# Two prompt tiles' expert output from picked rows, gathered by GpSimd and added by VectorE

## The diff under test

Prompt tiles 0 and 1 (`PICKY`) leave the dense path: no gates are spread for them, and their columns are gone from the output matmuls. Their hidden values are stored in an array of their own in DRAM. For each of the 128 picks of a token, GpSimd gathers the activation (one element a partition) and the row of V (1024 values a partition, 128 partitions) by indirect DMA; the rows go through a ring of four slots. VectorE multiplies row by weight and adds it to `own_acc`, one instruction for a tile and a pick, 256 in all, spread between the sums of output groups 6 to 29 (`rows_due`). The PSUM ring has seven banks in place of six, except in the last group. Semaphores whose work is over are used a second time, and tiles are placed anew. Of 1088 tokens, 832 (`TD`) stay dense.

```diff
@@ -40,14 +40,21 @@
 PICK = 5
 PICKED = SELECT0 + PICK * (NT + 1)
 GATE0 = PICKED + 2
-QUADS = T // 4
+PICKY = 2
+SP_T = 128 * PICKY
+DSEQ, TD = SEQ - SP_T, T - SP_T
+DT = NT + 1 - PICKY
+QUADS = TD // 4
+ROWS = 4
+FIRST_ROWS = 6
 GATE1 = GATE0 + QUADS // 4
 HALF = 16
 QUAD = 4
 TURN = GATE1 + 3
 NQUAD = PK // QUAD
-OGRP = 2 * (NT + 1)
-O_BANKS = 6
+OGRP = 2 * DT
+O_BANKS = 7
+LAST_BANKS = 6
 
 C_ID, C_FLIP, C_TRIL, C_BD, C_IOTA, C_OH, C_MASK, C_ROW = 0, 128, 256, 384, 448, 576, 960, 1344
 C_W = C_ROW + SAMPLE
...
@@ -64,7 +71,8 @@
 
     toep_d = nc.dram_tensor("toeplitz_rows", [NH, TOEP], F32).ap()
     x3_d = nc.dram_tensor("x_before_peer", [T, D], F32).ap()
-    hid_d = nc.dram_tensor("hidden_after_gelu", [PK, 128, T], F32).ap()
+    hid_d = nc.dram_tensor("hidden_after_gelu", [PK, 128, TD], F32).ap()
+    hid_own = nc.dram_tensor("hidden_of_own_tokens", [PK * 128 * SP_T, 1], F32).ap()
     gates_d = nc.dram_tensor("gates", [QUADS // HALF, 128, PK, 4 * HALF], F32).ap()
 
 
...
@@ -201,39 +209,64 @@
     gsum = sb("gsum", [128, 2, PH])
     after_small = cursor[0]
     cursor[0] = at_v16
-    gh = sb("gh", [128, T], F32R)
+    gh = sb("gh", [128, TD], F32R)
     assert cursor[0] <= after_small
+
+    cursor[0] = base0 + 31
+    cst_at = (base0 + 31) // 32 * 32
+    cursor[0] = cst_at + 4 * C_OH
+    picked = sb("picked", [128, PICKY, 3, HK])
+    assert cursor[0] <= cst_at + 4 * C_ROW
...
     stack = sb("stack", [128, SAMPLE])
+    own_acc = sb("own_acc", [128, PICKY, D])
     assert cursor[0] <= after_g
     cursor[0] = after_g
     vh1 = sb("vh1", [128, QUAD, D], F32R)
     vl1 = sb("vl1", [128, QUAD, D], F32R)
-    w1 = sb("w1", [128, QUAD, 2 * T], F32R)
+    w1 = sb("w1", [128, QUAD, 2 * TD], F32R)
+    rows_a = sb("rows_a", [128, ROWS // 2, D])
     assert cursor[0] <= after_x
     cursor[0] = after_x
-    acc = sb("acc", [128, NT + 1, D])
-    w0b = sb("w0b", [128, 2, 2 * T], F32R)
+    acc = sb("acc", [128, DT, D])
+    rows_b = sb("rows_b", [128, ROWS // 2, D])
+    assert cursor[0] >= at_sel
+    w0b = sb("w0b", [128, 2, 2 * TD], F32R)
+    assert cursor[0] <= end
     vh, vl = (vh0, vh1), (vl0, vl1)
 
     def wboth(par, j):
 
         return w1[:, j, :] if par else (w0a, w0b)[j // 2][:, j % 2, :]
 
-    O_ORDER = [NT] + list(range(NT))
+    def row_slot(i):
+
+        return (rows_a, rows_b)[i % ROWS // 2][:, i % 2, :]
+
+    O_ORDER = [NT] + list(range(PICKY, NT))
     Y_ORDER = [0, 1, 2, 3, NT, 4, 5, 6, 7]
 
     def slot(t):
 
-        return (t + 1) % (NT + 1)
+        return 0 if t == NT else t - PICKY + 1
+
+    def whole(t):
+
+        return own_acc[:, t, :] if t < PICKY else acc[:, slot(t), :]
     cursor[0] = common
     yo = sb("yo", [128, 2, D])
     ysq = sb("ysq", [128, D])
...
@@ -1239,13 +1290,16 @@
         def picking(t, like):
             for j in range(PICK):
                 hidden_block(e, SELECT0 + t * PICK + j, SELECT0 + like * PICK + j)
-            if like >= 1:
+            if like >= PICKY + 1:
                 picks_transposed(e, t - 1, (like - 1) % 2)
 
-        picking(0, 0)
-        with e.Fori(1, NT, 4) as t:
+        for t in range(PICKY + 1):
+            picking(t, t)
+        with e.Fori(PICKY + 1, NT - 1, 4) as t:
             for k in range(4):
-                picking(t + k, 1 + k)
+                picking(t + k, PICKY + 1 + k)
+        for t in range(NT - 1, NT + 1):
+            picking(t, t)
         hidden_block(e, PICKED, PICKED)
         picks_transposed(e, NT, NT % 2)
         hidden_block(e, PICKED + 1, PICKED + 1)
@@ -1255,9 +1309,9 @@
                 hidden_block(e, GATE0 + t * 8 + j, GATE0 + j, t * 32 + j * 4)
 
         gating(0, 8)
-        with e.Fori(1, NT) as t:
+        with e.Fori(1, QUADS // 32) as t:
             gating(t, 8)
-        gating(NT, 4)
+        gating(QUADS // 32, QUADS % 32 // 4)
         for g in range(GATE1, NB):
             hidden_block(e, g, g)
...
@@ -1394,21 +1452,32 @@
...
+            ch(nc.vector.tensor_reduce(sel_of(t, s_), slots, AX.X, ALU.add))
+        if t < PICKY:
+            own_places(ch, t)
+
+    def own_places(ch, t):
+
+        block_first = i16f[:, :, :].rearrange("p a b -> p (a b)")
+        ch(nc.vector.scalar_tensor_tensor(block_first, picked[:, t, 1, :], float(PK), picked[:, t, 0, :], op0=ALU.mult, op1=ALU.add))
+        ch(nc.vector.scalar_tensor_tensor(where[:, t, 0, :], picked[:, t, 0, :], float(PK), picked[:, t, 1, :], op0=ALU.mult, op1=ALU.add))
+        ch(nc.vector.tensor_scalar(where[:, t, 1, :], block_first, float(SP_T), own_row[:, 0:1], ALU.mult, ALU.add))
+        nc.vector.sem_inc(sem("own_places"), 1)
 
     def softmaxed(e, ch, t):
         p = width(t)
-        g2 = sel[0:p, t % 2, 2, :].rearrange("p (h k) -> p h k", h=PH)
+        g2 = sel_of(t, 2).rearrange("p (h k) -> p h k", h=PH)
         e.wait_ge(sem("c_exp"), t + 1)
         ch(nc.vector.tensor_reduce(gsum[0:p, 0, :], g2, AX.X, ALU.add))
         ch(nc.vector.reciprocal(gsum[0:p, 1, :], gsum[0:p, 0, :]))
         ch(nc.vector.tensor_tensor(g2, g2, wide(gsum[0:p, 1, :], TOPK), ALU.mult))
-        e.sem_inc(sem("c_sel"), 1)
+        if t >= PICKY:
+            e.sem_inc(sem("c_sel"), 1)
 
     def h_dve(e, ch):
         e.wait_ge(sem("x3_out"), (NT + 1) * 16)
...
@@ -1464,20 +1535,21 @@
         e.wait_ge(sem("w_lo"), (qd + 1) * QUAD)
         for k in range(OGRP):
             t, h = O_ORDER[k // 2], k % 2
+            ring = LAST_BANKS if known(qd, NQUAD - 1) else O_BANKS
             if known(qd, 0) and k < O_BANKS:
                 if k == 0:
                     e.wait_ge(sem("gelu"), NB * NG)
             else:
-                e.wait_ge(sem("added"), qd * OGRP + k - O_BANKS + 1)
+                e.wait_ge(sem("added"), qd * OGRP + k - (ring if k >= ring else O_BANKS) + 1)
             c = slice(h * 512, (h + 1) * 512)
             if t == NT:
-                parts = [(wboth(par, b)[:, SEQ:SEQ + 2 * SAMPLE], v_[par][:, b, c]) for b in range(QUAD) for v_ in (vh, vl)]
+                parts = [(wboth(par, b)[:, DSEQ:DSEQ + 2 * SAMPLE], v_[par][:, b, c]) for b in range(QUAD) for v_ in (vh, vl)]
             else:
-                low = T + SAMPLE + t * 128
+                high, low = (t - PICKY) * 128, TD + SAMPLE + (t - PICKY) * 128
                 parts = [(wboth(par, b)[:, o:o + 128], v_[par][:, b, c])
-                         for b in range(QUAD) for o, v_ in ((t * 128, vh), (low, vh), (t * 128, vl))]
-            mm_sum(ps[:, k % O_BANKS, :], parts, "output")
-            if known(qd, NQUAD - 1) and k == 9:
+                         for b in range(QUAD) for o, v_ in ((high, vh), (low, vh), (high, vl))]
+            mm_sum(ps[:, k % ring, :], parts, "output")
+            if known(qd, NQUAD - 1) and k == 5:
                 sample_summed(e)
 
     def sample_summed(e):
...
@@ -1519,11 +1591,39 @@
             if t == NT:
                 e.wait_ge(sem("s_whole"), 2)
             else:
-                e.wait_ge(sem("added"), (NQUAD - 1) * OGRP + 2 * t + 4)
+                if t < PICKY:
+                    e.wait_ge(sem("row_used"), (t + 1) * HK)
+                else:
+                    e.wait_ge(sem("added"), (NQUAD - 1) * OGRP + 2 * (t - PICKY) + 4)
             need(e, "y_rstd", i)
             if i == 0:
                 e.wait_ge(sem("w_lo"), PK)
-            nc.scalar.activation(ysq[0:p, :], acc[0:p, slot(t), :], ACT.Square, accum_out=ssq[0:p, 0:1]).then_inc(sem("y_ssq"), 1)
+            nc.scalar.activation(ysq[0:p, :], whole(t)[0:p, :], ACT.Square, accum_out=ssq[0:p, 0:1]).then_inc(sem("y_ssq"), 1)
+
+    def act_fetched(e, t, c):
+
+        e.indirect_dma_start(own_act[:, t, c:c + 1], None, hid_own, bass.IndirectOffsetOnAxis(ap=where[:, t, 1, c:c + 1], axis=0),
+                             element_offset=t * 128).then_inc(sem(f"own_act_in_{t}"), 16)
+
+    def row_fetched(e, i):
+
+        t, c = divmod(i, HK)
+        need(e, "row_used", i - ROWS + 1)
+        e.indirect_dma_start(row_slot(i), None, v_w.rearrange("a b d -> (a b) d"),
+                             bass.IndirectOffsetOnAxis(ap=where[:, t, 0, c:c + 1], axis=0)).then_inc(sem(f"row_in_{i % ROWS}"), 16)
+
+    def rows_pool(e):
+        e.wait_ge(sem("own_places"), PICKY)
+        for k in range(2):
+            e.wait_ge(sem(f"hid_out_{k}"), PK // 2 * 32)
+        for i in range(ROWS):
+            row_fetched(e, i)
+        for c in range(HK):
+            act_fetched(e, 0, c)
+        for i in range(ROWS, PICKY * HK):
+            row_fetched(e, i)
+            if i - ROWS < HK:
+                act_fetched(e, 1, i - ROWS)
 
     def o_pool(e, ch):
         for i, t in enumerate(Y_ORDER):
...
@@ -1552,17 +1652,35 @@
         if qd == 0 and k in (0, 4, 12):
             part = (0, 4, 12).index(k)
             e.wait_ge(sem(f"acc_in_{part}"), 32 if part == 0 else 16)
-        nc.vector.tensor_tensor(acc[:, slot(t), c], acc[:, slot(t), c], ps[:, k % O_BANKS, :], ALU.add).then_inc(sem("added"), 1)
```

(127 more changed lines are left out.)

21 lines of the change are left out of this document (11 added, 10 removed).

## What the kernel has to compute

```python
def peer_ffn(x, g, w_q, keys, e_u, e_v):
    ...
        q = (xt @ w_q).reshape(PEER_BLOCK, PEER_HEADS, 2, PEER_HALF)
        s = jnp.einsum('thpc,hpnc->thpn', q, keys).astype(jnp.float32)
        s1, i1 = lax.top_k(s[:, :, 0], PEER_TOPK)
        s2, i2 = lax.top_k(s[:, :, 1], PEER_TOPK)
    ...
        sc, pos = lax.top_k(cand, PEER_TOPK)
        eidx = jnp.take_along_axis(cidx, pos, axis=-1)
        gate = jax.nn.softmax(sc, axis=-1)
        act = jax.nn.gelu(jnp.einsum('thkd,td->thk', e_u[eidx], xt).astype(jnp.float32))
        w = (gate * act).astype(xt.dtype)
        return jnp.einsum('thk,thkd->td', w, e_v[eidx])
```

## Where the time went without the edit

| what | before |
|---|---|
| time, median of 3 | 4182.09 us (4174.97 to 4183.16) |
| profiled execution, span | 4175.1 us |
| mean granted TensorE clock | 0.995 |
| TensorE busy | 4122.7 us, 99% |
| VectorE busy | 2402.3 us, 58% |
| ScalarE busy | 1284.5 us, 31% |
| GpSimd busy | 412.5 us, 10% |
| mean DMA rate | 116 GB/s |

### Profiler output for the unedited kernel

One profiled execution on the slowest core, in us unless ns is written; L12 is line 12 of the kernel. 1 busy time (PEld: TensorE's weight loads), 2 busy tenths in 40 slices (PEclk: granted clock), 3 DMA queues, 4 the chain that ended last, 5 costly groups with the idle time before them and its releaser, 6 DMA issues.

```text
span 4175.1 us, 56184 instructions
## 1 busy us (share of the span) xinstructions
PE 4122.7 (99%) x22038; PEld 3620.3 (87%) x22038; DVE 2402.3 (58%) x4596; ACT 1284.5 (31%) x2696; POOL 412.5 (10%) x262
## 2 busy tenths in 40 slices
PE   8999999999999999999999999999999999999999
PEld 5666577899999999999999999888888888888887
DVE  2333224215999847788887872355555555555554
ACT  2222112211222226666666663111111111111111
POOL 0000010111221221111111112000000000000000
PEclk9999899999999999999999999999999999999999
DMA  5000230111222223444333435655555555555552
GB/s 194 0 0 0 79 129 26 56 36 58 94 94 84 94 91 117 164 154 163 143 138 148 164 153 190 191 143 134 139 136 141 141 140 141 133 142 135 141 141 75
DMA packets 386592, 484.85 MB, mean 116 GB/s; under 512 B 290720, under 2 KB 308648, under 8 KB 383208
## 3 DMA queue, kind: packets, MB, share of 16 engines
q1 hardware_dynamic: 383976, 411.43, 33.1%
q10 hardware_dynamic: 2448, 71.30, 4.0%
HBM read 329.78 MB, written 153.89 MB: 116 GB/s over the span
## 4 chain that ended last, share of the span: by engine, by line
PE 98%; DMA 1%; DVE 1%; ACT 0%; issue 0%; ACTq 0%; SPq 0%; DVEq 0%; POOL 0%; POOLq 0%
PE ps L337 47%; PE ps L1191 41%; PE ps L1229 3%; PE ps L1207 1%; PE ps L331 1%; DMA xres<-x 1%; PE ps L409 0%; PE ps L353 0%; PE ps L966 0%; PE ps L984 0%; PE ps L435 0%; PE ps L489 0%; PE ps L959 0%; PE ps L979 0%; PE ps L487 0%; DMA toeplitz_rows<-PT 0%
## 5 line engine op out<-in xcount | busy, mean ns | idle before, releaser
L1191 PE MATMUL ps<-xh,uh 128*128 128x364 f32 (+1 forms) x3456 | 1137.5, 329 | 0.8 <-ACT hid L1322 0.8
L1191 PE MATMUL ps<-xl,uh 128*128 128x364 f32 (+1 forms) x3456 | 1136.4, 329 | 0.0
L1191 PE MATMUL ps<-xh,ul 128*128 128x364 f32 (+1 forms) x3456 | 1135.2, 328 | 0.0
L1555 DVE TENSOR_TENSOR acc<-acc,ps 128x512 f32<-128x512 f32 x576 | 392.0, 686 | 670.7 <-PE ps L337 670.7
L337 PE MATMUL ps<-vh,w 128*128 128x512 f32 x2176 | 681.5, 390 | 4.6 <-issue 4.6
L1191 PEld LDWEIGHTS ps<-xh,uh 128*128 128x128 f32 x3456 | 650.4, 188 | 4.2 <-issue 3.0
L1191 PEld LDWEIGHTS ps<-xl,uh 128*128 128x128 f32 x3456 | 650.1, 188 | 0.2 <-issue 0.2
L1191 PEld LDWEIGHTS ps<-xh,ul 128*128 128x128 f32 x3456 | 649.6, 188 | 0.0
L1349 POOL TENSOR_TENSOR ul<-ur,uh 128x1024 fp32r<-128x1024 f32 x144 | 355.1, 2466 | 1522.4 <-ACT uh L1267 1522.4
L337 PEld LDWEIGHTS ps<-vh,w 128*128 128x128 f32 x2176 | 408.9, 188 | 90.8 <-issue 5.8
L337 PE MATMUL ps<-vl,w 128*128 128x512 f32 x1152 | 449.1, 390 | 0.0
(11 more groups left out here) (239 smaller groups left out, 4654.9 us busy)
## 6 DMA issues: line engine op xcount, KB each, us to landing
hidden_after_gelu<-hid SPq DMA_DIRECT2D x128, 544.0 KB, 3.0
gates<-gs ACTq DMA_DIRECT2D x17, 4096.0 KB, 11.3
act_in<-hidden_after_gelu SPq DMA_DIRECT2D x128, 544.0 KB, 5.8
gate_in<-gates SPq DMA_DIRECT2D x128, 544.0 KB, 7.4
ur<-u_t SPq DMA_DIRECT2D x128, 512.0 KB, 4.4
vr<-v_w SPq DMA_DIRECT2D x128, 512.0 KB, 3.6
ur<-wq SPq DMA_DIRECT2D x16, 512.0 KB, 4.3
win<-w_in SPq DMA_DIRECT2D x2, 2048.0 KB, 12.8
```

The costliest lines, as they stand in the source:

```text
L1191: i = nc.tensor.matmul(ps[:, h_bank(like, k), 0:w], lhsT, rhs, start=(m == 0), stop=(m == len(parts) - 1))
L1555: nc.vector.tensor_tensor(acc[:, slot(t), c], acc[:, slot(t), c], ps[:, k % O_BANKS, :], ALU.add).then_inc(sem("added"), 1)
```

## A guess before measuring

The prediction took TensorE to bound the kernel, with VectorE becoming a second bound: 4182 - 347 - 29 = 3806 us, plus 72 us given back, about 3880 us; 8 times in 10 between 3800 and 4080 us.

## Timing with the edit

New time over old: 0.9121, so faster.

The changed kernel takes 3812.64 us (median of 4 runs, 3809.53 to 3813.07) against 4181.48 us before: 0.9121 of the time, 95% interval 0.9109 to 0.9133. The profiled execution spans 3807.7 us, against 4175.1 us before.

A forecast was written before the change was run, and what follows sets the result against it.

The forecast's parts named there:

- 1536 fewer output matmuls at 0.2257 us each, 347 us: Output stage, TensorE: a group of four experts falls from 208 to 160 matmuls; 32 groups save 10.8 us each, 347 us.
- 64 fewer quads of gates, 29 us: Gate matmuls, about 125 us of the chain: quads of tokens shrink from 272 to 208, saving 29 us more.
- A base of 3806 us if nothing else bounded: Whole kernel: 4182 - 347 - 29 = 3806 us if nothing else came to bound the output stage.
- VectorE becomes a second bound: Output groups with additions: VectorE's 36.7 us against TensorE's 36.1; about 39 us a group, 24 x 3 = 72 us given back.
- overlap of neighbours: VectorE in a group with additions: some unsized overlap of neighbours would come off its 36.7 us.
- waits between dependent additions: VectorE in a group with additions: waits between dependent additions would come on top of its 36.7 us; no size given.
- DMA comes close: Output stage: DMA, 54 to 55% busy at 140 GB/s, gets about 155 GB/s more from 512 KB per row every 3.4 us.
- GpSimd must issue a gather every 1.7 us: First half of a group's additions: GpSimd issues up to 21 gathers a group, one every 1.7 us; cost of each unknown.

## Review

### Why the prediction was right, and where a step missed

The forecast was 3880 us, faster, in a range from 3800 to 4080; measured were 3812.6 us, 67 us less than forecast and near the low end of the range.

**The main cause: TensorE bounds both of the last stages, and the change takes work from it while nearly everything it adds runs beside it.** Shown by taking the whole row path out again (no gathers, no additions): the dense work alone took 3798.6 us, so that gathers and additions together cost 14 us, against 383 us that the smaller dense work gives.

- *1536 fewer output matmuls at 0.2257 us each, 347 us.* Right: with the row path taken out, the output stage was 348.9 us shorter than before (1517.2 against 1168.3 us), and 336.9 us shorter with the rows in it. The pace of 443 matmuls in 100 us is the same before and after.
- *64 fewer quads of gates, 29 us.* Right, a little low: the hidden stage, which the gate matmuls are threaded through, got 31.8 us shorter.
- *A base of 3806 us if nothing else bounded.* 7.4 us too high, by the dense work alone at 3798.6 us. Some 3 us of that are the gates.
- *VectorE becomes a second bound; a group with additions lasts about 39 us instead of 36.1, and 72 us are given back.* This is the step that missed. The row path gives back 14 us. Two things in it were too high. First, I had summed durations: 36.7 us of VectorE in a group, over TensorE's 36.1. In the trace after, each instruction starts about 0.08 us before the noted end of the one ahead, and with some 41 instructions a group the sum by spacings is 33.5 us, 93% of 36.1; VectorE was busy 809 of the 882 us of the additions, 92%. Second, 36.7 over 36.1 is worth only 0.6 us a group, 14 us in all; the other 2.4 us of the 3 stood for waits, without a sum behind them. That the 14 us are also what was measured is chance: at 33.5 us a group VectorE is no bound, and the 14 us have other causes, told below. The run with every row added twice confirms the count: a group took 46.5 us, where spacings gave 46.3 and durations 50.3. The forecast had an overlap of neighbours in words, but set it off against waits between dependent additions that did not come: the program puts at least one sum between any two additions, and with one the next addition starts 1.79 to 1.80 us after the last, which is 1.20 + 0.60 with no wait in it. What VectorE did wait for was the gathers, 41.5 us in the stretch of the additions; for TensorE's sums it waited 31.2 us more, and that is all the room it had left.
- *DMA comes close: 155 GB/s more on top of 140.* Right as a load: about 300 GB/s and 0.96 to 0.98 busy. TensorE was not slowed by it directly: of its waits in the output stage the trace puts none down to a transfer. VectorE waited for rows 33 us in all in the stretch of the additions, and for the second tile's activations 8.7 us. That the room is small shows when the same rows are squeezed into half as many groups, with both tiles' activations gathered ahead: 4016.7 us, with VectorE waiting 89 us for rows and DMA still at 300 GB/s. Whether DMA's throughput or the ring of four slots held it there stays open.
- *GpSimd must issue a gather every 1.7 us; what one costs was not known.* The load was right, and it left GpSimd almost nothing. A gather takes 0.94 us plus 0.30 us to the next at the start of the stage. But beside the additions 59 gathers in 100 us keep GpSimd busy for 80 us, 1.36 us each, and with 0.30 us behind each it is taken for 98 of the 100 us. What lengthens them is in the last section.

Where the 14 us went, in the trace. Around 3300 us VectorE had used up tile 0's rows and stood for tile 1's activations, gathered one by one between the rows:

```profile
3290.55 1.27 DVE L1655 TENSOR_TENSOR acc<-acc,ps 128x512 f32<-128x512 f32 x2
3300.55 0.29 DVE L1664 TENSOR_TENSOR own_act<-own_act,picked 128x128 f32<-128x128 f32 x1 [8.73 <-DMA own_act<-hidden_of_own_tokens,where]
```

The program's order puts that wait there. The last activation of tile 1 is gathered behind row 131 (tile 1's fourth), and row 131 waits for the slot that tile 0's last row gives back. GpSimd was also behind: tile 0's last addition ended at 3287.55 us, and the last activation was issued at 3294.49 us. In the run that gathers both tiles' activations ahead of the ring VectorE never waited for them, though that run moved the rows as well; no run changes the order alone.

TensorE paid some 20 us after VectorE had gone on, when the work that VectorE was behind with came due. From 3300.55 us on VectorE worked almost without a pause, and at 3319 us TensorE stopped for 4.7 us, until VectorE had finished a low part of `w`:

```profile
PE ps L384 <- DVE w L1646: 5.1, 2, 4.7
```

The windows of 20 us around it:

```profile
core 0: us, PE busy (x) PEld busy (x) DVE busy (x) ACT busy (x) POOL busy (x), PEclk, DMA share, GB/s
...
3280.00:3300.00 20.00, 20.00 (x90) 16.57 (x89) 11.59 (x15) 2.92 (x3) 12.69 (x10) 1.00 0.91 280
3300.00:3320.00 20.00, 18.62 (x81) 14.76 (x79) 19.30 (x24) 3.70 (x4) 8.85 (x6) 1.00 0.73 220
3320.00:3340.00 20.00, 16.31 (x59) 13.22 (x60) 20.00 (x26) 5.55 (x6) 10.98 (x6) 0.83 1.02 332
3340.00:3360.00 20.00, 20.00 (x90) 16.53 (x90) 19.67 (x24) 2.75 (x3) 11.65 (x7) 1.00 1.04 340
```

Forty matmuls are missing from 3300 to 3340 us, 9 us: TensorE stood idle 5 us, and ran part of one window at the lower of its two clock levels (1.2 in place of 2.4 GHz), at a mean granted clock of 0.83, right after it had paused. The profiled executions with and without the row path differ by 12.0 us in the output stage, so 3 us remain, and they lie at its start, where the first gathers run together with the first experts' loads (DMA share 1.00 from 2620 to 2660 us): in the first 231 us of the stage TensorE started 982 matmuls, and 995 with the row path taken out. That part was not tried by itself. The 2 us between 12 and 14 are within what executions of one kernel differ by.

The seventh PSUM bank that comes with the change does not explain the hiding: with TensorE held to six sums ahead in place of seven the kernel took 3813.7 us.

### What to carry to other kernels

When work is put on an engine that will then be nearly full, count it by the distance from start to start in the timeline, not by the mean duration that the profile lists: at 41 instructions in 36 us the 0.08 us between the two made the difference between a bound and 7% of room. In this kernel VectorE at 92% beside TensorE at 100% cost almost nothing, with the additions spread evenly over 24 groups. With the same rows in 12 groups VectorE alone needs 46.3 us against TensorE's 36.1, the gathers held a group to 53.4 us, and the kernel took 204 us more. So a change that frees the bounding engine is worth its whole term only if every other engine still fits into the same stretch, and each has to be summed up for it: here VectorE, DMA and GpSimd all came out just below TensorE.

### What the runs showed of the hardware

- A gather on GpSimd takes 0.94 us, but longer when it is issued while VectorE runs an instruction with both inputs from SBUF. In the stretch of the additions 164 of the 380 gathers took more than 1.0 us, up to 4.57 us, and all of them ended 0.8 us after the noted end of such an instruction: of the one under which they were issued, or of a later one behind it. Issued under the first of an expert's four instructions they took 1.48 to 3.62 us. The 127 issued under a sum, which reads one input from PSUM, took 0.94 to 0.95 us. Gathers of the changed kernel:

```profile
3313.39 3.62 POOL L1612 DMA_INDIRECT rows_a<-v_w,where  x1 [0.85 <-DVE own_acc L1668]
3318.26 0.94 POOL L1612 DMA_INDIRECT rows_a<-v_w,where  x1 [1.25 <-DVE own_acc L1668]
3320.65 3.62 POOL L1612 DMA_INDIRECT rows_b<-v_w,where  x1 [1.46 <-DVE own_acc L1668]
```

  and VectorE beside them:

```profile
3313.04 1.02 DVE L1640 TENSOR_TENSOR act_in<-act_in,gate_in 128x832 f32<-128x832 f32 x1
3313.98 1.22 DVE L1642 TENSOR_TENSOR vl<-vr,vh 128x1024 fp32r<-128x1024 f32 x1
3315.11 0.22 DVE L1645 TENSOR_TENSOR w<-act_in,w 128x64 fp32r<-128x64 f32 x1
3315.25 0.95 DVE L1646 TENSOR_TENSOR w<-act_in,w 128x768 fp32r<-128x768 f32 x1
3316.12 0.68 DVE L1655 TENSOR_TENSOR acc<-acc,ps 128x512 f32<-128x512 f32 x1
```

  The four read both inputs from SBUF; the sum behind them reads one from PSUM. The first gather ends at 3317.01 us, 0.81 us after the noted end of the fourth and 0.89 us after the start of the sum. A gather, too, reads its places (`where`) from SBUF. The Trainium skill (SBUF — State Buffer, section "SBUF: two separate sides") says that a VectorE instruction with two SBUF inputs and a GpSimd one that reads SBUF lock each other out of a shared pair of ports. The trace agrees for GpSimd: on average a gather of an activation took 1.21 us instead of 0.94. It shows no delay of VectorE, whose additions took 1.27 to 1.35 us and whose sums and experts' instructions kept their durations. No run takes gathers and VectorE's instructions apart, so the cause is not isolated.

- Two additions right behind each other, the second waiting for the first by semaphore, start 1.38 us apart, while a sum starts 1.20 us after the addition ahead of it. From the timeline of the kernel with the rows in groups 18 to 29:

```profile
3704.58 1.27 DVE L1667 SCALAR_TENSOR_TENSOR own_acc<-rows_a,own_act,own_acc 128x1024 f32<-128x1024 f32 x1
3705.96 1.28 DVE L1667 SCALAR_TENSOR_TENSOR own_acc<-rows_b,own_act,own_acc 128x1024 f32<-128x1024 f32 x1
3707.16 0.68 DVE L1654 TENSOR_TENSOR acc<-acc,ps 128x512 f32<-128x512 f32 x1
```

  The Trainium skill (VectorE: DVE Perf Modes, section "The DRAIN you can't avoid") says of eight copies in a row that a semaphore after each costs nothing extra. Here an addition that waits for the one directly ahead, and adds to the same tile, starts 0.18 us later. With every row added twice, to one tile and then to the other, the second of a pair waits only for the addition before the first, and a pair is noted at 2.46 us together, so that the two start 1.19 us apart: nothing extra. For these additions the measurement decides; whether the wait or the common tile costs the 0.18 us stays open.
